# A hybrid streaming-encoder block on eight cores: the order of copies, exponentials and additions around two attentions

## The chip, the cores and the metric

The kernel runs on one Trainium2 chip, on all eight of its cores, as one program. Each core computes 128 of the 1024 rows of the output; nothing is exchanged between cores. The metric is the device time of the slowest core, in microseconds (us). Each core has TensorE (matrix products), VectorE (DVE), ScalarE (ACT), GpSimd (POOL) and SyncE (SP, which here only issues transfers). Engines run their own queues of instructions in order, and meet only at semaphores.

## The reference

One layer (DEPTH = 1) of a block with model width 1024 over 1024 tokens, in float32. Cut to what matters here:

```
u = rms(x) ; one projection u @ w_in gives the inputs of three mixers and their gates
A  sparse attention: 16 heads of 64 over the 256 best keys of each query (an indexer of 8 heads scores them)
     p = softmax(q . k / 8, not chosen keys at -inf) ; out = p @ v
B  sliding attention: 16 heads of 64, keys of this and the last chunk of 64, a learned sink per head
C  Mamba-2 scan: y = (C B^T * decay) x  +  C state * decay  +  skip
x = x + (sum_i sigmoid(g_i) * (mixer_i @ w_br_i)) @ w_out
x = x + cross attention to 256 memory tokens (4 heads of 256, QK-norm) @ wo
x = x + (silu(u @ w_gate) * (u @ w_up)) @ w_down         (inner width 2816)
```

## The kernel before

**Numbers in two parts.** Every weight product is done three times, with the operands split in a high part (rounded to the float format that TensorE reads fast) and a low part (the rest): high x high, high x low, low x high. ScalarE makes the high part of each weight chunk (line 1197, `round_chunks`), VectorE the low part (line 1629, `rest_chunks`), TensorE multiplies (line 656, `gemm`). Where one of these helpers stands in an engine's program sets when its chunk is ready for TensorE.

**The weight stream.** All weights lie in one stream of 200 chunks, mostly of 512 KB. SyncE fetches them in order into a ring of 7 buffers (`wraw`), with another 13 (`wffn`) for the last stage; a buffer is fetched anew once its low part is made. The split chunks (`wH`, `wL`) have a ring of 5 slots, so ScalarE may round chunk c once TensorE has used chunk c - 5. `round_past(name, less)` and `rest_past(name, less)` make all chunks up to 4 beyond the end of tile `name`, less `less`.

**Stages.** The order of work is written out by hand on each engine. After the projections and the scan come, in this order:

- *Sliding units* (8 units of two heads). TensorE: `b_scores(u)`, a product of gate0 or gate1 (`in_sliding`, 8 chunks), `b_values(u - 2)`, `b_turn(u - 1)` (transposes). VectorE: `b_max(u)` adds the mask and takes the maximum. ScalarE: `b_exp(u)`, two exponentials, and `b_copy(u - 1)`, which copies the transposed probabilities out of PSUM for `b_values`. Between them ScalarE rounds a chunk.
- *Sparse units* (16 heads). TensorE: `a_scores(u)` (4 products into banks 4 and 5, or 6 and 7), in the first 12 units a chunk of gate4, gate5 or swa0 (`in_sparse`) with the values of head u - 2 between its products, `a_turn(u - 1)`. VectorE: `a_max(u)` and one half of the copy, `a_copy(u - 1)` (line 1935); ScalarE: `a_exp(u)` (line 1454) and the other half (line 1461). `a_values(u)` on TensorE needs both halves. On VectorE `a_values(0)` (line 1945) scales the first 8 heads and so frees PSUM bank 0 for the next 8.
- *Decays*. `decays(n)`, n = 0 to 3, are 8 small products each in TensorE's trace (4 instructions in two passes) that spread the scan's sums; VectorE and ScalarE turn them into factors.
- *Branches*: swa1, dsa0, dsa1, then mem0 (keys of the memory), ssm0, ssm1, mem1, out0, out1, mem2, xq0, xq1, mem3. Behind dsa0 VectorE adds the skip (`y_tok`, line 2004), weighs the sliding branch (`merged`, in the trace `s_tok`, line 2008) and merges (`merge`, lines 1916 and 1919).
- *Cross query*: ScalarE copies each half of the product out of its bank (line 1566), which frees the bank for mem3; VectorE squares, sums and scales it.
- *Feed-forward*: 66 chunks.

A PSUM bank that several products use in turn is handed on by the semaphores `free` (`use_bank`, `free_of`): gate4 may begin only when gate1 has been read out by ScalarE.

Of the kernel before, what the change touches and what calls it, by code (L numbers as in the profile page):

```python
# [33 lines left out]
HEADS = 16  # L34
# [134 lines left out]
def build(nc, ap, out):  # L169
# [8 lines left out]
    with ctx:  # L178
# [468 lines left out]
        def _(pe):  # L647
# [279 lines left out]

            def b_turn(u):
                pe.wait_ge(b_e, 2 * u + 2)
                if u >= 2:  # L930
                    pe.wait_ge(b_cp, u - 1)
                turn_row(ps[:, 2 + u % 2, :], tmp[:, u % 2, :], 4).then_inc(b_t, 1)
# [14 lines left out]
            for u in range(PAIRS + 2):  # L947
                if u < PAIRS:
                    b_scores(u)
                if u == 2:  # L950
                    pe.wait_ge(m_g, MT)
                if u < len(in_sliding):
                    gemm(in_sliding[u][0], only=in_sliding[u][1])
# [16 lines left out]

            def a_scores(u):
                if u >= 2:
                    pe.wait_ge(a_mx0, u - 1)
                for half in range(2):
                    a = slice(half * 512, (half + 1) * 512)
                    dst = ps[:, 4 + 2 * (u % 2) + half, :]
                    mm(dst, dqs[:, u // 2, u % 2, :], kh[:, a], start=True, stop=False)
                    last = mm(dst, dqs[:, u // 2, u % 2, :], kl[:, a], start=False, stop=True)
                last.then_inc(a_s, 1)
# [47 lines left out]
            pe.wait_ge(b_mx0, HEADS)  # L1027
            for u in range(HEADS + 2):
# [3 lines left out]
                if u < HEADS:  # L1032
                    a_scores(u)
                values = a_values(u - 2) if u >= 2 else []
# [19 lines left out]
                if u == HEADS:  # L1054
                    pe.wait_ge(a_mx0, HEADS)
                    for n in range(3):
# [128 lines left out]
        def _(act):  # L1185
# [240 lines left out]
            for u in range(PAIRS + 1):  # L1426
                if u < PAIRS:
                    b_exp(u)
                if u >= 1:
# [40 lines left out]
            for u in range(HEADS + 1):  # L1470
                if 1 <= u <= len(in_sparse) and in_sparse[u - 1][1] == tiles[in_sparse[u - 1][0]][1] - 1:
                    read_sparse(in_sparse[u - 1][0])
                if u == 0:
                    rounded_set(1)
                if u < HEADS:
                    a_exp(u)
                if u >= 1:
# [31 lines left out]
            for i in range(3):  # L1509
                g_a = gates[:, i * D:(i + 1) * D]  # L1510
                act.activation(g_a, g_a, ACT.Sigmoid).then_inc(g_sig, 1)
                round_past("dsa0", max(1 - i, 0))
            nc.scalar.preload_act_table_set("natural_log_exp_and_others")
            round_past("dsa0")
# [46 lines left out]
            for i in range(2):  # L1561
                round_past(f"xq{i}")
# [5 lines left out]
                act.sem_inc(free_of(f"xq{i}"), 1)  # L1568
            act.wait_ge(c_q, 4)
# [48 lines left out]
        def _(dve):  # L1618
# [331 lines left out]
            for u in range(HEADS + 1):  # L1950
                if u < HEADS:
                    a_max(u)
                if u == 0:
                    rest_set(1)
                if u >= 1:
                    a_copy(u - 1)
                if u == HEADS // 2 + 1:
                    a_values(0)
# [41 lines left out]

            dve.wait_ge(d_off, GROUPS)
# [8 lines left out]
            rest_past("dsa0", 1)  # L2010
# [196 lines left out]
```

## Time and profile before

| | us |
|---|---|
| three timed runs | 624.08, 627.02, 627.41 (median 627.02) |
| the profiled execution | 625.5 |
| spans of its cores | 618.6 to 623.6 |
| busy on core 0: TensorE, VectorE, ScalarE, GpSimd | 596.6, 456.1, 414.4, 67.4 |
| chain that ended last: TensorE, VectorE, DMA, ScalarE | 76%, 13%, 5%, 4% |

The page is of core 0, the slowest. Busy time of TensorE runs from the start of a product to its modelled end and overlaps the next, so the place to look for lost time is a row's bracket: the idle time before it and its releaser. Three timed runs of the same kernel lie 3.3 us apart.

### The profile page before, as it was taken

What the parts mean: (1) busy time and instruction counts of PE and PEld (TensorE: products, weight loads), DVE (VectorE), ACT (ScalarE), POOL (GpSimd) and SP (SyncE); (2) the same over time, 40 slices, a digit from 0 to 9 for tenths busy, and PEclk for the clock granted to TensorE, in tenths of its full rate; (3) what the DMA queues carried; (4) which work ended last, traced back from release to release, by engine and by line L of the source; (5) the groups of instructions that cost most, each with busy time, mean ns of one, the idle gap of its engine ahead of it and who ended that gap; (6) DMA issues with size and microseconds to landing.
All of it is one profiled execution on the core that took longest, in us unless ns stands there. A gap on an engine that the chain in (4) does not pass through costs nothing.

```text
span 623.6 us, 8423 instructions; the slowest of 8 cores (618.6 to 623.6 us)
## 1 busy us (share of the span) xinstructions
PE 596.6 (96%) x3167; PEld 505.6 (81%) x3167; DVE 456.1 (73%) x531; ACT 414.4 (66%) x589; POOL 67.4 (11%) x168
## 2 busy tenths in 40 slices
PE   7989999999999999989899999989999899999996
PEld 7989987888888888779689888878868777788885
DVE  3775788553346499997766664899798858899994
ACT  5775566787757357969576554758547546977882
POOL 3111351232212001000031001000000000000000
PEclk9989999999999999999899999989999999999999
DMA  7843683311110019895132220668989857999960
GB/s 246 290 137 109 203 204 142 101 35 67 35 35 34 35 48 290 259 320 198 68 105 99 102 102 1 203 203 270 332 240 346 294 194 244 330 345 320 342 249 34
DMA packets 31848, 112.42 MB, mean 180 GB/s; under 512 B 3776, under 2 KB 4288, under 8 KB 31808
## 3 DMA queue, kind: packets, MB, share of 16 engines
q1 hardware_dynamic: 31808, 111.89, 54.9%
q8 instruction: 25, 0.41, 0.3%
q14 instruction: 15, 0.12, 0.1%
HBM read 111.35 MB, written 0.52 MB: 179 GB/s over the span
## 4 chain that ended last, share of the span: by engine, by line
PE 76%; DVE 13%; DMA 5%; ACT 4%; issue 2%; SPq 0%; DVEq 0%; ACTq 0%
PE ps L656 23%; PE ps L681 7%; PE ps L835 6%; PE ps L836 6%; PE ps L837 6%; DVE wL L1629 5%; PE ps L998 4%; DMA wraw<-in_wstream 3%; PE ps L859 2%; PE ps L701 2%; PE ps L703 2%; PE ps L702 2%; PE ps L1168 2%; PE ps L1169 2%; PE ps L1170 2%
## 5 line engine op out<-in xcount | busy, mean ns | idle before, releaser
L1629 DVE TENSOR_TENSOR wL<-wraw,wH 128x1024 fp32r<-128x1024 f32 x145 | 175.8, 1244 | 12.4 <-ACT wH L1197 10.3
L1197 ACT ACTIVATE wH<-wraw 128x1024 fp32r<-128x1024 f32 x151 | 155.5, 1054 | 26.4 <-PE ps L656 11.4
L1795 DVE SCALAR_TENSOR_TENSOR acc<-ps,pcol,acc 128x1023 f32<-128x1023 f32 (+5 forms) x36 | 41.3, 1148 | 59.4 <-ACT acc L1299 58.6
L835 PE MATMUL ps<-uH,wH 128*128 128x512 f32 x160 | 64.2, 401 | 0.6 <-DVE sc L1744 0.6
L837 PE MATMUL ps<-uH,wL 128*128 128x512 f32 x160 | 63.2, 395 | 0.0
L836 PE MATMUL ps<-uL,wH 128*128 128x512 f32 x160 | 63.2, 395 | 0.0
L656 PE MATMUL ps<-wH,a0H 128*128 128x512 f32 x128 | 52.7, 412 | 5.4 <-DVE wL L1629 3.9
L656 PE MATMUL ps<-wH,a1H 128*128 128x512 f32 (+1 forms) x144 | 56.3, 391 | 1.0 <-issue 0.7
L1629 DVE TENSOR_TENSOR wL<-wffn,wH 128x1024 fp32r<-128x1024 f32 x45 | 52.8, 1221 | 5.6 <-ACT wH L1197 4.0
L656 PE MATMUL ps<-wL,a1H 128*128 128x512 f32 (+1 forms) x144 | 55.4, 385 | 0.0
L656 PE MATMUL ps<-wH,a1L 128*128 128x512 f32 (+1 forms) x144 | 55.2, 383 | 0.0
L656 PE MATMUL ps<-wL,a0H 128*128 128x512 f32 x128 | 52.2, 408 | 0.0
L656 PE MATMUL ps<-wH,a0L 128*128 128x512 f32 x128 | 52.0, 406 | 0.0
L1197 ACT ACTIVATE wH<-wffn 128x1024 fp32r<-128x1024 f32 x45 | 46.5, 1058 | 8.2 <-PE ps L656 4.9
L998 PEld LDWEIGHTS ps<-kvt,pT 128*128 128x128 f32 x256 | 37.3, 191 | 9.4 <-ACT pT L1461 5.8
L1340 ACT ACTIVATE counted<-sc,small 128x1024 f32<-128x1024 f32 x31 | 38.3, 1235 | 5.8 <-POOL small L578 5.6
L998 PE MATMUL ps<-kvt,pT 128*128 128x64 f32 x256 | 35.8, 264 | 3.6 <-ACT pT L1461 2.1
L835 PEld LDWEIGHTS ps<-uH,wH 128*128 128x128 f32 x160 | 30.0, 188 | 8.0 <-DVE sc L1744 1.0
L837 PEld LDWEIGHTS ps<-uH,wL 128*128 128x128 f32 x160 | 30.0, 188 | 7.3
L836 PEld LDWEIGHTS ps<-uL,wH 128*128 128x128 f32 x160 | 30.0, 188 | 7.0
L656 PEld LDWEIGHTS ps<-wH,a0H 128*128 128x128 f32 x128 | 24.5, 191 | 12.1 <-DVE wL L1629 4.8
L1454 ACT ACTIVATE tmp<-tmp,small 128x1024 f32<-128x1024 f32 x16 | 19.9, 1242 | 21.6 <-DVE small L1929 21.6
(323 smaller groups left out, 1264.3 us busy)
## 6 DMA issues: line engine op xcount, KB each, us to landing
wraw<-in_wstream SPq DMA_DIRECT2D x151, 512.0 KB, 6.0
wffn<-in_wstream SPq DMA_DIRECT2D x45, 512.0 KB, 12.9
xin<-in_x_win SPq DMA_DIRECT2D x4, 512.0 KB, 9.2
wraw<-in_wstream SPq DMA_DIRECT2D x4, 344.0 KB, 9.5
kvt<-in_x_win SPq DMA_DIRECT2D x2, 512.0 KB, 8.9
sc<-in_x_win SPq DMA_DIRECT2D x2, 512.0 KB, 8.2
mtok<-in_mem SPq DMA_DIRECT2D x2, 512.0 KB, 10.3
sc<-in_bar SPq DMA_DIRECT2D x1, 512.0 KB, 5.4
```

Of the source, the lines that this page charges most:

```text
L656: done = mm(*args, **kwargs)
L681: last = turn(dst[:, k * P:(k + 1) * P], src[:, k * P:(k + 1) * P], ident[:, :])
L701: mm(dst, uH[:, b, k, :], cH[:, k, :], start=(k == 0), stop=False)
L835: mm(dst, w, uH[:, b0:b1, k, :], start=(k == 0), stop=False)
L836: mm(dst, w, uL[:, b0:b1, k, :], start=False, stop=False)
L837: last = mm(dst, wl, uH[:, b0:b1, k, :], start=False, stop=(k == KT - 1))
L998: ins = mm(ps[:, bank_no(f"dv{half}"), o:o + HD], pT[:, u % 2, b * P:(b + 1) * P], kvt[:, b, HD:2 * HD], start=(b == 0), stop=(b == NB - 1))
L1197: act.activation(hi, src, ACT.Copy).then_inc(w_hi, 1)
L1340: act.activation(counted[:, :], sc[:, :], ACT.Sign, scale=sm_(TNEG), bias=sm_(TMAG), accum_out=sm_(TSUM))\
L1454: act.activation(tmp[:, u % 2, :], tmp[:, u % 2, :], ACT.Exp, bias=sm_(DNEG + u), scale=sm_(N_Q + u), accum_out=sm_(DSUM + u))\
L1629: dve.tensor_tensor(lo, src, hi.bitcast(F32), ALU.subtract).then_inc(w_lo_d, 1)
L1795: dve.scalar_tensor_tensor(out=acc[:, t % 2, a + back:S], in0=conv_out(t)[:, 0:S - a - back], scalar=col(CW + tap * XC + j), in1=acc[:, t ...
```

## The change

Ten edits, none of which changes what is computed:

- TensorE: `a_scores` takes the halves it does; sparse head 0 is scored in the two last steps of the sliding loop, one half each, ahead of the values there. In the sliding loop the gate product comes ahead of the wait for `m_g`. `decays(0)` comes ahead of the values of head 14.
- ScalarE: `b_copy(0)` ahead of `b_exp(1)`; `a_copy(u - 1)` ahead of `a_exp(u)` in unit 1 and from unit 12 on; two chunks (mem0) rounded ahead of the table load behind the sigmoids; the second half of the cross query copied one chunk sooner.
- VectorE: `a_values(0)` ahead of `a_copy(8)`; the low part of dsa1's chunk 2 ahead of the skip's addition, that of chunk 3 ahead of `merge(0)`.

```diff
+            def a_scores(u, halves=(0, 1)):
+                if u >= 2:
+                    pe.wait_ge(a_mx0, u - 1)
+                for half in halves:
...
+                if 1 in halves:
+                    last.then_inc(a_s, 1)
...
             for u in range(PAIRS + 2):
                 if u < PAIRS:
                     b_scores(u)
+                if u < len(in_sliding):
+                    gemm(in_sliding[u][0], only=in_sliding[u][1])
+                if u == PAIRS:
+                    pe.wait_ge(b_mx0, HEADS)
+                if u >= PAIRS:
+                    a_scores(0, (u - PAIRS,))
                 if u == 2:
                     pe.wait_ge(m_g, MT)
-                if u < len(in_sliding):
-                    gemm(in_sliding[u][0], only=in_sliding[u][1])
...
-            pe.wait_ge(b_mx0, HEADS)
             for u in range(HEADS + 2):
...
-                if u < HEADS:
+                if 1 <= u < HEADS:
                     a_scores(u)
+                if u == HEADS:
+                    pe.wait_ge(a_mx0, HEADS)
+                    decays(0)
...
                 if u == HEADS:
-                    pe.wait_ge(a_mx0, HEADS)
-                    for n in range(3):
+                    for n in range(1, 3):
                         decays(n)
...
             for u in range(PAIRS + 1):
+                if u == 1:
+                    b_copy(0)
                 if u < PAIRS:
                     b_exp(u)
-                if u >= 1:
+                if u >= 2:
                     b_copy(u - 1)
...
+                copy_first = u == 1 or u >= len(in_sparse)
+                if copy_first:
+                    a_copy(u - 1)
                 if u < HEADS:
                     a_exp(u)
-                if u >= 1:
+                if u >= 1 and not copy_first:
                     a_copy(u - 1)
...
+            round_past("dsa0")
+            round_past("dsa1", 2)
             nc.scalar.preload_act_table_set("natural_log_exp_and_others")
-            round_past("dsa0")
             round_past("dsa1")
...
             for i in range(2):
-                round_past(f"xq{i}")
+                round_past(f"xq{i}", i)
                 done(act, f"xq{i}")
...
+            round_past("xq1")
             act.wait_ge(c_q, 4)
...
+                if u == HEADS // 2 + 1:
+                    a_values(0)
                 if u >= 1:
                     a_copy(u - 1)
-                if u == HEADS // 2 + 1:
-                    a_values(0)
...
+            rest_past("dsa0", 1)
             dve.wait_ge(d_off, GROUPS)
...
-            rest_past("dsa0", 1)
+            rest_past("dsa0")
             merge(0, "dsa", 0, 0)
```

## Rows read from the trace of the kernel before

**Rows 1.** Spans of the cores with the mean granted clock of TensorE, slowest core.
```profile
core 0: 623.6 us, clock 0.989
core 1: 619.3 us, clock 0.999
```

**Rows 2.** Timeline, TensorE, core 0: start, length, engine, line, operation, idle before it.
```profile
276.92 0.50 PE L656 MATMUL ps<-wH,a0H 128*128 128x512 f32 x1 [0.93 <-DVE xkT L1849]
...
435.72 0.39 PE L910 MATMUL ps<-wH,mH 128*128 128x512 f32 x1
```

**Rows 3.** Timeline, ScalarE, core 0, sliding unit 1, first exponential.
```profile
277.71 0.60 ACT L1418 ACTIVATE tmp<-tmp,small 128x256 f32<-128x256 f32 x1 [2.12 <-DVE small L1866]
```

**Rows 4.** Waits of TensorE, core 0: released by what; us in all, times, longest.
```profile
PE ps L940 <- ACT pT L1424: 2.3, 3, 1.0
```

**Rows 5.** Chain of waits in order of time: start, length, six products of a chunk.
```profile
281.55 1.40 PE ps L656 x6
```

**Rows 6.** Timelines of ScalarE and VectorE, core 0, at the end of the sliding units.
```profile
300.60 0.59 ACT L1368 ACTIVATE gates<-ps 128x512 f32<-128x512 f32 x1
...
301.57 1.29 DVE L1893 TENSOR_TENSOR y_tok<-ps,small 128x512 f32<-128x512 f32 x2 [0.37 <-PE ps L940]
```

**Rows 7.** Windows, core 0: stretch, length, busy PE, PEld, DVE, ACT, POOL; clock; DMA, GB/s.
```profile
299.50:303.50 4.00, 3.79 (x14) 3.35 (x15) 1.80 (x5) 1.69 (x4) 0.00 (x0) 0.57 0.00 0
409.00:413.00 4.00, 4.00 (x13) 3.14 (x13) 4.00 (x4) 1.38 (x2) 0.00 (x0) 0.57 0.84 208
```

**Rows 8.** Windows, core 4, early sparse units.
```profile
312.50:316.50 4.00, 4.00 (x20) 3.85 (x20) 0.01 (x1) 0.89 (x3) 0.00 (x0) 0.57 0.17 68
```

**Rows 9.** Timeline, TensorE, core 1: the same two products as in rows 2.
```profile
274.96 0.50 PE L656 MATMUL ps<-wH,a0H 128*128 128x512 f32 x1 [0.93 <-DVE xkT L1849]
...
431.61 0.39 PE L910 MATMUL ps<-wH,mH 128*128 128x512 f32 x1
```

**Rows 10.** Timelines of TensorE, ScalarE and VectorE, core 0, sparse unit 2.
```profile
311.59 0.43 PE L998 MATMUL ps<-kvt,pT 128*128 128x64 f32 x2 [1.61 <-ACT pT L1461]
...
309.72 1.24 ACT L1454 ACTIVATE tmp<-tmp,small 128x1024 f32<-128x1024 f32 x1 [2.18 <-DVE small L1929]
...
309.61 0.68 DVE L1935 COPY pT<-ps 128x512 f32<-128x512 f32 x1
```

**Rows 11.** Timeline, TensorE, core 0, later sparse units and decays.
```profile
352.27 0.41 PE L998 MATMUL ps<-kvt,pT 128*128 128x64 f32 x2 [0.60 <-DVEq L1948]
...
366.35 2.00 PE L998 MATMUL ps<-kvt,pT 128*128 128x64 f32 x16 [0.50 <-ACT pT L1461]
...
377.56 1.97 PE L998 MATMUL ps<-kvt,pT 128*128 128x64 f32 x16 [0.87 <-DVE pT L1935]
...
380.25 2.84 PE L1010 MATMUL ps<-tri,dts 128*128 128x128 f32 x24
```

**Rows 12.** Timelines of TensorE and VectorE, core 0, dsa1.
```profile
407.34 0.51 PE L656 MATMUL ps<-wH,a0H 128*128 128x512 f32 x1 [2.14 <-DVE wL L1629]
...
403.67 1.23 DVE L2004 TENSOR_TENSOR y_tok<-xk,q_tok 128x1024 f32<-128x1024 f32 x1
...
406.06 1.23 DVE L1629 TENSOR_TENSOR wL<-wraw,wH 128x1024 fp32r<-128x1024 f32 x1
```

**Rows 13.** Timelines of TensorE and ScalarE, core 0, cross query.
```profile
488.78 0.51 PE L910 MATMUL ps<-wH,mH 128*128 128x512 f32 x1 [1.35 <-ACTq L1568]
...
487.05 1.06 ACT L1197 ACTIVATE wH<-wraw 128x1024 fp32r<-128x1024 f32 x1 [0.61 <-DMA wraw<-in_wstream]
```

**Rows 14.** Windows, core 0, later stages, columns as in rows 7.
```profile
424.00:484.00 60.00, 58.84 (x268) 47.15 (x267) 53.17 (x53) 38.53 (x47) 0.00 (x0) 1.00 0.94 303
524.00:600.00 76.00, 75.27 (x336) 61.53 (x337) 68.41 (x64) 64.32 (x70) 0.00 (x0) 1.00 1.00 333
600.00:612.00 12.00, 12.00 (x80) 10.92 (x79) 11.06 (x12) 9.74 (x11) 0.00 (x0) 1.00 0.26 105
```

**Rows 15.** Timeline, ScalarE, core 0, last weight copy.
```profile
611.49 1.07 ACT L1197 ACTIVATE wH<-wffn 128x1024 fp32r<-128x1024 f32 x1 [0.32 <-PE ps L1170]
```

More of the change, by code:

```diff
@@ L926, in b_scores @@
                 last.then_inc(b_s, 1)
+            def a_scores(u, halves=(0, 1)):
+                if u >= 2:
+                    pe.wait_ge(a_mx0, u - 1)
+                for half in halves:
+                    a = slice(half * 512, (half + 1) * 512)
+                    dst = ps[:, 4 + 2 * (u % 2) + half, :]
+                    mm(dst, dqs[:, u // 2, u % 2, :], kh[:, a], start=True, stop=False)
+                    last = mm(dst, dqs[:, u // 2, u % 2, :], kl[:, a], start=False, stop=True)
+                if 1 in halves:
+                    last.then_inc(a_s, 1)
             def b_turn(u):
@@ L968, in from_set @@
                             ready={0: (st_lo, 2 * (s - 1) + 1), 4: (st_lo, 2 * (s - 1) + 2)})
[L971 to L979, printed above, removed]
             def a_turn(u):
```

## The prediction

> **What bounds the kernel now.** I read the view of spans and clocks first, then TensorE's timeline for its idle stretches, then the timelines of ScalarE and VectorE around each, and last the windows with clock and DMA. The slowest core takes 623.6 us [rows 1]; the run that was profiled took 625.5 us, 1.9 more, and the median of the three timed runs is 627.02, 1.5 above it. The reader is to see that TensorE is nearly always at work, and that what is left to win is a list of short waits, each with its releaser. The change touches ten of them on core 0: 0.93 at the start of the sliding units [rows 2], three for the sliding copy, 2.3 in all and the longest 1.0, one of them there too and two of 0.7 at their end [rows 4], 1.61 in sparse unit 2, 0.60, 0.50 and 0.87 later [rows 10, 11], 2.14 in dsa1 [rows 12], and 1.35 in the cross query [rows 13]: 10.3 us.
>
> A second loss follows from the first. In two stretches of 4 us the granted clock is 0.57, that is about 3.4 us at the 1.2 GHz level, and both come right after waits: one covers the last sliding values, the first sparse scores and the gate product, the other dsa1 and mem0 [rows 7]. Core 4 has one after the sparse wait too [rows 8]. Core 1, with a mean clock of 0.999 [rows 1], has none of them: from the same sliding product (276.92 against 274.96) to the first mem1 product (435.72 against 431.61) core 0 falls behind by 4.11 - 1.96 = 2.15 us [rows 2, 9]. So two low stretches cost 2.15 together, not 2 x 1.7, since part of each lies over waits that are there anyhow.
>
> **The change part by part.** All on core 0, cumulated: each part's gain moves everything behind it, because the engines follow TensorE there.
>
> 1. *Copy ahead of exponential, sliding unit 1; weight product ahead of the wait for m_g.* ScalarE sits idle for 2.12 us before the exponential at 277.71, and the copy of unit 0 stands behind it [rows 3]. It moves into that idle time. The gate product of unit 2 (6 products, 1.40 us [rows 5]) no longer waits for the memory gain (0.93): it runs from about 275.9 to 277.2 instead of 276.9 to 278.6, the memory gain is complete by then, and the values follow at once, their own wait of 1.0 gone too [rows 4]. But the turn behind them needs the exponential of unit 1, which ends at 278.9 as before, and in the next unit the copy is again behind an exponential: values(1) start at 281.7 instead of 282.8. So 1.1 us of the 0.93 + 0.96; bounds 0 and 1.9.
>
> 2. *Sparse scores of head 0 in the sliding tail.* They cost 4 products of 1.40 / 6 = 0.23 us at full clock [rows 5], 1.0 with the start, and go into the two waits of 0.7 [rows 4], one half each (0.46). Banks 4 and 5 are free: VectorE's last maximum is done before 295. What comes next after the last sliding values is gate4, which needs gate1's bank. ScalarE frees it with the copy that begins at 300.60 [rows 6], and nothing hurries that one. At full clock the values end near 300.6 and gate4 can start at 301.25: of the 1.0 us there stay 0.4. The stationary turn behind it needs VectorE's scaled output, which begins at 301.57 only because the values end late [rows 6]; in the new order it ends about when gate4 does. Bounds 0 and 1.0.
>
> 3. *Copy ahead of exponential, sparse unit 1.* TensorE waits 1.61 us until 311.59 for ScalarE's copy, which stood behind the exponential of 1.24 us at 309.72; VectorE's half of the same copy runs 309.61 to 310.29 [rows 10]. Afterwards that half is last: product near 310.4, gain 1.2. Bounds 0 and 1.6. The exponential isn't delayed, its maximum comes at 309.7 anyway.
>
> 4. *a_values(0) ahead of a_copy on VectorE in unit 9.* The wait of 0.60 for the bank goes; VectorE idles there and the inputs are complete before the turn that its copy waits for. Gain 0.6, bounds 0 and 0.6.
>
> 5. *Copy first from unit 12 on.* The wait of 0.50 at 366.35 goes [rows 11]. The exponentials start up to 1.1 us later, since ScalarE now waits for the turn first. Chain: turn, copy 0.6, exponential 1.24, handoffs, some 2.1 us; beside it TensorE has scores 0.95 and values 1.84 = 2.8. 0.7 us of cover per unit. Gain 0.5; if the cover were gone, the excess would count in each of four units.
>
> 6. *decays(0) ahead.* The 24 small products take 2.84 us, 8 of them 0.9; they move into the wait of 0.87 [rows 11]. Gain 0.9, bounds 0 and 0.9.
>
> 7. *Low parts ahead of additions.* VectorE works without a pause from 403.67 (y_tok 1.14, merged 1.25) to the low part at 406.06 that TensorE waits for until 407.34 [rows 12]. Ahead of both additions it is ready at 404.8, before TensorE comes (405.0). But the next one (dsa1, chunk 3) now comes behind both additions, at about 408.4, while TensorE wants it at 407.3; and mem0's first comes behind merge(0), at 411.0, while TensorE wants it at 409.8. So 2.14 becomes 1.1 + 1.2: mem0 begins about 0.4 earlier on a core without a low clock, and VectorE, whose sum of work is the same, comes no sooner with what ssm0 needs. I count 0; bounds -0.5 and +0.5. Moving ScalarE's two weight copies ahead of its table load is hidden: TensorE wants neither before 410.
>
> 8. *Cross query copied sooner.* On core 0 the copy stands behind the weight copy of 487.05, and TensorE waits 1.35 for the bank that it frees [rows 13]. It now comes at 486.4, behind the weight copy before, and the wait goes; the query's own chain on VectorE begins as much sooner and adds 0.2. 1.6 us. On cores whose weights come earlier it gives nothing: bounds 0 and 1.7.
>
> 9. *The clock.* With 4 large products in the tail and a wait of 0.5 instead of 1.61 in unit 2 the low stretches near 300 and 313 should go; near 409 TensorE has its 6 products between two short waits, and I expect that one gone on most cores. Gain 2.1 on core 0, bounds 0 and 3.4.
>
> Sum on core 0: 1.1 + 0.4 + 1.2 + 0.6 + 0.5 + 0.9 = 4.7 on every core, + 1.6 + 2.1 = 8.4: span 615.2. The slowest core need not be the same, and some core will keep or find a low stretch; for that I add 1.3, about one of them less its overlap: 616.5. With 1.9 around the span 618.4, with the 1.5 between profile and median 619.9.
>
> Core 0 has low stretches behind the very waits behind which core 1 has none. The Trainium skill (TensorE: Matmul & The Clock Gate, Part 1: The HAM clock gate) says that the chip looks at activity in a free-running way, not reset by the kernel's start, so that one kernel meets it differently from run to run; the two cores agree with it. By it the new waits of 1.1 and 1.2 are drawn anew on each of eight cores, and the slowest keeps its low stretches: the second case below.
>
> **Rivals.** *The slowest core keeps its low clock.* For it: core 4 has a stretch that core 0 hasn't [rows 8], and there are new waits at 407 and 410. Against: the tail and unit 2 lose most of their idle time. Then only the 4.7 stay, and perhaps 0.5 of the cross query: 627.0 - 4.7 = 622.3.
>
> *The transfers hold the gain back.* From 424 to 484 the DMA is 0.94 busy at 303 GB/s; a 512 KB chunk then takes 1.7 us, while TensorE eats one in 1.4 [rows 14]. If this stream started no sooner, all that was won before 424 would be waited off at xq, and only the cross query's part stay: 625.4. Against: the queue's transfers are let go by VectorE's low parts, which move with TensorE.
>
> *Slower: the last stage becomes DMA-bound.* From 524 to 600 the DMA is at 1.00 and 333 GB/s (1.57 us a chunk against 1.4 eaten), so the lead shrinks; yet no wait for it stands there. The eight cores now come closer together, and if a shared memory then gives less, the 66 chunks cost from the point where the lead is used up. After 600 the DMA moves 105 GB/s x 12 us = 1.3 MB more, so it is done near 604 [rows 14]; ScalarE takes the last chunk at 611.5 [rows 15]. That is 7 us of lead over 66 chunks, 0.11 us each: from 1.68 us a chunk the end waits for the DMA, and each further 0.01 us is 0.66. To lose the whole 7.1 of the forecast it takes 1.79 us a chunk, and at 1.83 it is 630. Nothing in the rows speaks for so much.
>
> *The change doesn't do what it says:* ScalarE's exponentials in units 12 to 15 become the wait (part 5). At 0.5 us beyond the cover it takes 2 of the 8: 622.
>
> **How the numbers follow.** Forecast 0.57 (619.9, its own range 617.5 to 621.6); low clock kept 0.20 (622.3); transfers 0.09 (625.4); late exponentials 0.05 (622); slower 0.04 (630); more than I see, because small waits go that I left alone, 0.05 (616). About 0.5% (3.1 us, below 623.9) is what a measurement can tell from no change. Faster: 0.57 + 0.20 + 0.05 + 0.05 less 0.02 = 0.85; same 0.11; slower 0.04. Range 616.5 to 623.4: it takes in the two middle cases and the upper bounds of parts 1 to 4, and leaves out the rest.
>
> **What would show it.** In the changed profile: no wait before the second sliding values but one of about 0.5 in the next unit; scores at L977's products between the last two values, and 0.4 to 0.6 idle ahead of gate4; a wait near 0.5 in sparse unit 2, released by VectorE; none at the former 352, 366 and 377; two waits of about 1.1 where there was one of 2.14; none for L1568; granted clock 1.00 in those stretches on most cores. Wrong would be: waits of TensorE for ScalarE's exponentials in the last sparse units, waits for wraw or wffn behind 470, or a clock below 1 on the slowest core in the same three places.

## The result, and the profile after

The changed kernel takes 618.12 us (median of six runs, 617.18 the lowest) beside 627.21 us for the kernel before: a ratio of 0.9859, 95% interval 0.9832 to 0.9886. The forecast was 619.9 us with 616.5 to 623.4. In some runs a group of four cores has a clearly lower clock and the time is longer (646 and 690 us in two of the six here); the medians count such runs, which moves none below 623 us by more than 0.4 us, and the ratios leave them out.

Spans and mean granted clock of four of the cores, changed kernel; core 7 is the slowest, core 6 the fastest of the eight:

```profile
core 0: 614.8 us, clock 0.997
core 1: 613.7 us, clock 0.999
...
core 6: 612.5 us, clock 0.999
core 7: 616.1 us, clock 0.994
```

Core 0 went from 623.6 to 614.8 and core 1 from 619.3 to 613.7 [rows 1]. The cores before lay 5.0 us apart and now lie 3.6 apart.

Busy time of each engine, changed kernel, from the page:

```profile
PE 593.4 (96%) x3167; PEld 502.6 (82%) x3167; DVE 456.0 (74%) x531; ACT 414.4 (67%) x589; POOL 67.5 (11%) x168
```

As many products as before and the same work on VectorE and ScalarE: only waits and clock changed. TensorE's own busy time fell by 3.2 us (596.6 to 593.4) although it does the same products. That goes with the clock (0.989 and 0.994), since a product at half speed is busy for longer: on core 3 of the first experiment below the same score product is busy for 0.63 us at 300.9, at half speed, and for 0.40 at 306.2, behind it. The figure compares two different cores.

Waits of TensorE from 270 to 470 us (waited for, us in all, times, longest). Core 2 is shown because it was nearly free of low clock in both kernels. Before:

```profile
PE ps L656 <- DVE wL L1629: 3.0, 3, 2.1
...
PE ps L998 <- ACT pT L1461: 2.1, 2, 1.6
...
PE ps L656 <- DVE a1L L1907: 0.5, 1, 0.5
```

After:

```profile
PE ps L656 <- DVE wL L1642: 1.7, 3, 0.8
PE ps L910 <- DVE wL L1642: 1.0, 1, 1.0
PE ps L681 <- ACT tmp L1424: 0.8, 1, 0.8
PE ps L656 <- DVE a1L L1920: 0.6, 1, 0.6
PE ps L951 <- ACT pT L1430: 0.4, 2, 0.2
PE ps L656 <- ACT gates L1374: 0.4, 1, 0.4
PE ps L1003 <- issue: 0.4, 1, 0.4
```

The rows left out of the first are the sliding copy of [rows 4] and the waits of 0.9, 0.9 and 0.6 of [rows 2, 11]. 10.3 us of waits in all became 5.3, so 5.0 us are gone on a core that had hardly any clock to win. Line numbers moved: 1629 is now 1642, 940 is 951, 998 is 1003.

To see where a gain arises without the noise of a core's start, I give times from **the mark**, the start of the transposes of the sliding stage in TensorE's timeline. The mark and two later milestones, the scan's state products and mem0's first product, core 2, before:

```profile
261.37 1.04 PE L681 MATMUL ps<-ident,s_tok 128*128 128x128 f32 x8
...
388.22 1.88 PE L1069 MATMUL ps<-xin,bc 128*128 128x512 f32 x4
408.54 0.40 PE L910 MATMUL ps<-wH,mH 128*128 128x512 f32 x1
```

and after:

```profile
261.99 1.03 PE L681 MATMUL ps<-ident,s_tok 128*128 128x128 f32 x8
...
384.00 1.88 PE L1075 MATMUL ps<-xin,bc 128*128 128x512 f32 x4
...
403.93 0.47 PE L910 MATMUL ps<-wH,mH 128*128 128x512 f32 x1 [1.00 <-DVE wL L1642]
```

Differences of such rows, on cores without low clock (the two ends are read off in the same way for all milestones):

| us after the mark | cores 1 to 3 before | after | core 0 before | cores 4, 7 before |
|---|---|---|---|---|
| second values of the sliding stage | 20.14 | 19.0 | 20.14 | 20.1 |
| transposes behind gate4 | 40.4 | 39.1 | 41.97 | 42.0 |
| state products | 126.9 | 122.05 | 128.45 | 130.1 |
| mem0 | 147.2 | 142.0 | 150.06 | 151.7 |

After, all eight cores agree within 0.15 us at each of the last three. Before, they were up to 4.6 us apart at mem0. From here on I also use the lengths between two milestones, since a core can be up to 0.6 us off already at the second values, ahead of the part in question. The sparse stage (transposes behind gate4 to state products) took 86.5 us before on the five cores without low clock there and takes 83.0 on all eight after: 3.5 us less.

The kernel before also prices its low stretches. A core with one near 300 needs 21.8 us from the second values to the transposes where the others need 20.3; a core with one near 312 needs 88.1 us for the sparse stage and not 86.5; a core with one near 409 has mem1 44.6 us behind the state products and not 44.0. So the first two cost 1.6 us each and the last 0.65: of the 2.15 us that the prediction gave to both of core 0's, most was the first one.

### The profile page after: what moved, and what is told of

It is laid out like the page before. It is cut to its first block, busy times and chain, and to the rows that moved or that the text cites. A ratio compares the mean times of both kernels' runs of the same rounds, so it can differ in the third digit from the quotient of the medians.

```text
span 616.1 us, 8423 instructions; the slowest of 8 cores (612.5 to 616.1 us)
## 1 busy us (share of the span) xinstructions
PE 593.4 (96%) x3167; PEld 502.6 (82%) x3167; DVE 456.0 (74%) x531; ACT 414.4 (67%) x589; POOL 67.5 (11%) x168
## 4 chain that ended last, share of the span: by engine, by line
PE 76%; DVE 12%; ACT 5%; DMA 4%; issue 2%; SPq 0%; DVEq 0%; ACTq 0%
PE ps L656 24%; PE ps L681 7%; PE ps L835 6%; PE ps L837 6%; PE ps L836 6%; DVE wL L1642 5%; PE ps L1003 4%; DMA wraw<-in_wstream 2%; PE ps L859 2%; ACT wH L1203 2%; PE ps L701 2%; PE ps L702 2%; PE ps L703 2%; PE ps L1174 2%; PE ps L1176 2%
## 5 line engine op out<-in xcount | busy, mean ns | idle before, releaser
L656 PE MATMUL ps<-wH,a1H 128*128 128x512 f32 (+1 forms) x144 | 56.6, 393 | 2.8 <-ACT xv L1571 1.2
L656 PEld LDWEIGHTS ps<-wH,a1H 128*128 128x128 f32 x144 | 27.1, 188 | 8.9 <-issue 2.8
```

Source lines behind the costliest of these rows:

```text
L656: done = mm(*args, **kwargs)
```

## The experiments

The first four ran together on one chip, which I call the first, with the kernel before beside them (627.27 us). The changed kernel was not among them: its time is that of the result, taken beside 627.21 us, so the two sets meet in their ratios to the kernel before. Only the ratio of the fourth stands clear of the changed kernel's interval; for the other three the milestones carry the argument.

### Scores of head 0 back behind the sliding values

```
-                if u == PAIRS:
-                    pe.wait_ge(b_mx0, HEADS)
-                if u >= PAIRS:
-                    a_scores(0, (u - PAIRS,))
...
+            pe.wait_ge(b_mx0, HEADS)
             for u in range(HEADS + 2):
...
-                if 1 <= u < HEADS:
+                if u < HEADS:
                     a_scores(u)
```

> The changed kernel with one part undone: the four score products of sparse head 0 stand again behind the last sliding values. Theory A (the part pays twice: 0.2 to 0.4 us of TensorE's order on every core, and the clock): from the transposes of the memory tokens to the next sliding-to-sparse turn (L681 on y_tok) cores without a low stretch need 0.2 to 0.4 us more than in the changed kernel (39.1), and on two to five of the eight cores the granted clock falls to the lower level again near 299 to 303, which costs these another 1.5 us; the slowest core is 0.5 to 2 us longer. Rival B (only the order counts, the low stretch near 300 went for another reason, the earlier sliding copy): no core has a low stretch near 300, and the time is within 0.5 us of the changed kernel. Rival C (the part did nothing): all cores as before.

Measured: 619.75 us, ratio to before 0.9871 (0.9845 to 0.9897). On six cores the transposes behind gate4 begin a little later than the 39.1 of the changed kernel (39.35 to 39.4 on four of them, so 0.25; counted from the second values, 0.3 on the mean of the six). On cores 3 and 5 they begin at 42.8 and 42.1, as TensorE fell to half speed: counted from the second values, 2.8 us more than on the other six. Core 3, its two waits in TensorE's timeline:

```profile
296.37 1.10 PE L951 MATMUL ps<-skv,pT 128*128 128x64 f32 x8 [0.69 <-ACT pT L1427]
298.60 1.93 PE L951 MATMUL ps<-skv,pT 128*128 128x64 f32 x8 [0.69 <-ACT pT L1427]
```

and its windows, columns as in [rows 7]:

```profile
298.50:302.00 3.50, 3.40 (x12) 3.11 (x13) 1.72 (x4) 1.58 (x4) 0.00 (x0) 0.52 0.03 9
302.00:305.50 3.50, 3.50 (x11) 2.72 (x11) 1.45 (x3) 0.00 (x0) 0.00 (x0) 0.50 0.00 0
306.00:310.00 4.00, 4.00 (x24) 3.38 (x23) 3.60 (x6) 2.64 (x5) 0.00 (x0) 1.00 0.04 3
```

The first theory holds: the move itself is worth 0.25 us, less than the 0.4 of the sum, and it also keeps the clock, at a dearer price than the 1.5 us expected. In the ten profiles of kernels that keep the scores in the tail no core is at half speed near 300 us. Two waits of 0.69 us came ahead of 7 us at the 1.2 GHz level on this core; on core 2 of the same kernel the same two waits came ahead of none.

### Low parts back behind the additions

```
-            rest_past("dsa0", 1)
             dve.wait_ge(d_off, GROUPS)
...
-            rest_past("dsa0")
+            rest_past("dsa0", 1)
             merge(0, "dsa", 0, 0)
```

> The changed kernel with VectorE's two low parts back behind the two additions (the part 7 of the prediction undone, ScalarE's two weight copies left ahead of the table load). Theory A (VectorE's sum of work sets the pace there): one wait of 2.1 us instead of 0.9 + 1.0, mem0 begins 0.3 to 0.5 us later, but mem1 begins at the same time as in the changed kernel within 0.2 us on cores without a low stretch; some cores have the low clock again near 404 to 410 and these begin mem1 0.6 us later. Time 0 to 0.8 us more than the changed kernel. Rival B (the wait counts in full): mem1 and the end 0.4 us or more later on every core. Rival C (the low stretch counts in full): 1.7 us on the cores that have it.

Measured: 618.92 us, ratio 0.986 (0.9834 to 0.9885), against 0.9859 for the changed kernel: the times alone can't tell the two apart. The traces can. All eight cores have the one wait again, here core 2, and all eight fall to half speed at its end or behind it, core 0 for 7 us:

```profile
401.52 0.50 PE L656 MATMUL ps<-wH,a0H 128*128 128x512 f32 x1 [2.12 <-DVE wL L1642]
```

Windows of core 0, same kernel:

```profile
400.00:403.50 3.50, 3.50 (x13) 3.12 (x13) 3.35 (x5) 1.66 (x2) 0.00 (x0) 0.50 0.46 150
403.50:407.00 3.50, 3.50 (x11) 2.70 (x11) 3.50 (x4) 1.06 (x1) 0.00 (x0) 0.60 0.79 303
```

Mem0 begins at 143.7 instead of 142.0 (core 0: 145.1), but mem1 only at 166.75 instead of 165.95 (core 0: 168.1). Half of the 1.7 us is given back there, in all likelihood because VectorE gets ahead with its low parts while TensorE runs slowly. So this part is worth 0.8 us at mem1, and 2.2 on core 0, and is what keeps the clock near 400.

How much of that is the order and how much the clock, the kernel before tells, which has the same wait and on four cores no low stretch near 409:

| us behind the state products | changed | before, cores 1, 2, 3, 6 | before, cores 0, 4, 5, 7 | this version, cores 1 to 7 |
|---|---|---|---|---|
| low stretch there | none | none | 3.5 us | 3.5 us |
| mem0 | 19.9 | 20.3 | 21.6 | 21.6 |
| mem1 | 43.85 | 44.0 | 44.6 to 44.7 | 44.6 to 44.75 |

The order alone is worth 0.4 us at mem0 and 0.1 at mem1; the rest is the clock. The last two columns agree, although this version keeps ScalarE's two weight copies ahead of the table load and the kernel before does not: that move, which no run undoes by itself, changes neither milestone.

### Cross query copied later again

```
-                round_past(f"xq{i}", i)
+                round_past(f"xq{i}")
```

> The changed kernel with the second half of the cross query copied again behind all chunks of mem3. Theory A (it pays only where the chunks of mem3 arrive late): from mem1's first product to the query's turn the changed kernel needs 55.7 to 55.9 us on seven cores; undone, one to four cores need 1.0 to 2.2 us more, with a wait of TensorE for the bank that L1566's copy frees, the others nothing. The slowest core is 0 to 2 us longer. Rival B (the copy was late everywhere): all cores 1 us or more longer. Rival C (the gain of 2.2 us on core 0 came from transfers that were earlier, not from the order): no core is longer.

Measured: 620.42 us, ratio 0.9878 (0.9839 to 0.9918). From mem1 to the transposes of the cross query it takes 56.6 to 58.3 us, against 55.7 to 57.2 in the changed kernel: longer on each of the eight cores, by 0.8 to 2.4 us. Four cores lose 1.1 to 2.4 us, as the first theory has it, but the other four lose 0.8 to 0.9 where it has nothing. Core 0 and core 2:

```profile
481.35 0.50 PE L910 MATMUL ps<-wH,mH 128*128 128x512 f32 x1 [1.24 <-ACTq L1580]
486.16 1.09 PE L681 MATMUL ps<-ident,q_tok 128*128 128x128 f32 x8 [0.34 <-DVE q_tok L2098]
```
```profile
479.55 0.50 PE L910 MATMUL ps<-wH,mH 128*128 128x512 f32 x1 [0.20 <-ACTq L1580]
484.36 1.09 PE L681 MATMUL ps<-ident,q_tok 128*128 128x128 f32 x8 [0.34 <-DVE q_tok L2098]
```

The wait for the bank has its old size on core 0 (1.35 in [rows 13]). The prediction gave cores with early weights nothing; core 2 gains 0.76 us, of which the trace shows 0.20 and 0.34 as waits, neither of them there in the changed kernel. So with the other parts in place the order there counts on every core.

### Copies behind the exponentials again in the sparse stage

```
-                copy_first = u == 1 or u >= len(in_sparse)
+                copy_first = False
```

> The changed kernel with the copies of the sparse units behind the exponentials again, in unit 1 and from unit 12 on. Theory A: the waits of 1.61 us in unit 2 and of 0.50 and 0.87 us late come back less what VectorE's half and the moved decays already took: 1.2 + 0.5 = 1.7 us later at the scan's state product (L1069) on every core, and the low clock near 312 comes back on one to four cores with up to 1.7 us more. Time 1.7 to 3.5 us more than the changed kernel. Rival B (the clock is safe once the tail is filled): 1.7 us and no low stretch. Rival C (with the copy first the late exponentials cost what it gained in the last units): only 1.2 us.

Measured: 622.31 us, ratio 0.9917 (0.9891 to 0.9942). This is the dearest part, dearer than the 1.7 to 3.5 us expected. The state products begin at 124.2 instead of 122.05 on cores 0, 2 and 5, but 0.3 of that is there at the transposes already (39.4 instead of 39.1), ahead of anything that this version changes. The sparse stage itself, core 2:

```profile
302.34 1.04 PE L681 MATMUL ps<-ident,y_tok 128*128 128x128 f32 x8
...
387.13 1.88 PE L1075 MATMUL ps<-xin,bc 128*128 128x512 f32 x4
```

It takes 84.8 us here, 84.8 to 84.9 on cores 0, 3 and 5 too, where the changed kernel has 83.0: 1.8 us. Core 7 takes 86.4, cores 1, 4 and 6 take 88.4 to 88.7, as the clock falls behind the wait of 1.6. Waits of core 2 and windows of core 1:

```profile
PE ps L1003 <- ACT pT L1469: 2.1, 2, 1.6
```
```profile
310.00:313.00 3.00, 3.00 (x13) 2.71 (x13) 0.00 (x0) 1.12 (x2) 0.00 (x0) 0.50 0.37 146
313.00:316.50 3.50, 3.50 (x15) 3.11 (x15) 1.51 (x2) 1.51 (x3) 0.00 (x0) 0.50 0.00 0
```

Parts 3 and 5 of the prediction (1.2 + 0.5) measured 1.8 us without the clock, 3.4 with 3.5 us of half speed, and 5.4 to 5.7 with 7 us of it. The waits add up to 2.1 us, 0.4 of the first of which the changed kernel keeps.

The next four ran on another chip, which takes 645.32 us for the kernel before. There every core is granted less for most of the time from some point on, 128 us after the mark on most and 163 on the others, shown here by the windows of core 0 of the last of the four:

```profile
300.00:400.00 100.00, 99.58 (x663) 87.63 (x662) 71.02 (x118) 64.37 (x94) 9.63 (x4) 0.99 0.32 102
...
560.00:600.00 40.00, 40.00 (x158) 33.25 (x157) 32.55 (x30) 28.35 (x29) 0.00 (x0) 0.81 1.00 332
```

The times of these four lie within 2 us of each other and have no ratio with an interval, so they rank nothing. I read the milestones ahead of that point, which agree with the first chip's within 0.6 us, and mem0, which three of the four have 19.9 us behind the state products, as the changed kernel has on the first chip.

### Sliding copy and gate product back in their old places

```
-                if u == 1:
-                    b_copy(0)
                 if u < PAIRS:
                     b_exp(u)
-                if u >= 2:
+                if u >= 1:
                     b_copy(u - 1)
...
                 if u == 2:
                     pe.wait_ge(m_g, MT)
+                if u < len(in_sliding):
+                    gemm(in_sliding[u][0], only=in_sliding[u][1])
```

> The changed kernel with its first part undone: in the sliding attention ScalarE's copy of unit 0 stands behind the exponential of unit 1 again, and the gate's product of each unit behind TensorE's wait for the memory's gained copy. Theory (the page's wait was one chain of ScalarE work, 1.1 us of it removed): TensorE's second values product of the sliding attention begins 20.1 us after its first turning product again instead of 19.0 us, every later milestone is 1.1 us later, and the median goes from 618.1 to 619.2 us, plus what the clock adds on single cores (a wait of 1.6 to 2.1 us comes back some 12 us into a stretch of full speed; before the change core 0, 4, 6 and 7 had a stretch at half speed of 3.5 us near 299 to 303 us: 1.5 to 1.9 us more on such a core). Rival (the wait would have been absorbed later, at the gate's bank or the sparse units): later milestones stay where the changed kernel has them, time 618.1 to 618.4 us.

Measured, on cores 0 to 3: second values at 20.3 us, transposes behind gate4 at 40.3, state products at 123.3, each some 1.1 us later than in the kernels beside it that keep the part and change nothing ahead of the milestone (19.2, 39.3, 122.2). The median is 637.59, beside 637.26 and 636.9 for two others, so its time says little. The part is worth 1.1 us and none of it is absorbed up to the state products. Its waits, core 2:

```profile
278.56 0.50 PE L656 MATMUL ps<-wH,a0H 128*128 128x512 f32 x1 [0.43 <-DVE xkT L1860]
281.17 1.11 PE L951 MATMUL ps<-skv,pT 128*128 128x64 f32 x8 [0.95 <-ACT pT L1430]
```

The wait for the memory gain is 0.43 here and not 0.93 [rows 2], that for the copy 0.95. No core of this kernel had a stretch at half speed near 300 us, where cores 0, 4, 6 and 7 of the kernel before had one. So it isn't this part that decides on the clock there; with the scores put back it was lost on two cores.

### First half scaled later, first decays later

```
-                if u == HEADS // 2 + 1:
-                    a_values(0)
                 if u >= 1:
                     a_copy(u - 1)
+                if u == HEADS // 2 + 1:
+                    a_values(0)
...
-                if u == HEADS:
-                    pe.wait_ge(a_mx0, HEADS)
-                    decays(0)
```

> The changed kernel with two parts of the sparse stage undone: VectorE scales the first half of the sparse output behind its copy of unit 8 again, and TensorE's first decay product stands behind the last products of the sparse stage again. Theory (both waits on the path): the decay and state products begin 1.4 to 1.5 us later (0.6 for the scaling, 0.9 for the decays; 123.5 us after the sliding anchor instead of 122.05 us), and the median is 619.5 us. Rival (both were waits behind another that ended as late): 122.1 to 122.6 us and 618.1 to 618.6 us. With the copy undone (measured 2.1 us at the same milestone) this should add up to the 3.5 us by which the sparse stage became shorter.

Measured: 637.26 us; state products at 124.0 instead of 122.2 on cores 0 to 3. The sparse stage takes 84.7 us on all eight cores instead of 83.0, so 1.7 us; the two waits, core 2:

```profile
349.06 0.41 PE L1003 MATMUL ps<-kvt,pT 128*128 128x64 f32 x2 [0.60 <-DVEq L1959]
...
373.76 1.97 PE L1003 MATMUL ps<-kvt,pT 128*128 128x64 f32 x16 [0.88 <-DVE pT L1946]
```

Both waits come back as read in [rows 11], 1.48 in all, and some 0.2 us beside them. With the 1.8 us of the copies this makes 3.5, which is just what the changed kernel took off the stage: the four parts add up, and none of them covers for another.

### The gating product on GpSimd

```
-            dve.wait_ge(g_sig, 2)
-            read_out(dve, "swa0", "swa1")
-            dve.tensor_tensor(merged[:, :], merged[:, :], gates[:, D:2 * D], ALU.mult).then_inc(g_swa, 1)
...
+            def weigh_sliding():
+                pool.wait_ge(g_sig, 2)
+                read_out(pool, "swa0", "swa1")
+                pool.tensor_tensor(merged[:, :], merged[:, :], gates[:, D:2 * D], ALU.mult).then_inc(g_swa, 1)
```

> The changed kernel, with the product of the sliding output and its gates made by GpSimd, which is idle there, instead of VectorE, where it takes 1.22 us right ahead of the gating of the sparse output. Theory (VectorE's sum of work paces TensorE between the state products and the memory product, so the order of low parts could only move the wait and not remove it): the two waits for low parts, 0.9 and 1.0 us, shrink by 1.2 us together, the memory's first product begins 140.8 us after the anchor instead of 142.0, and of this 0.9 to 1.2 us reach the end: 617.0 us. Rival (VectorE is not the pace; the low parts wait for ScalarE's rounding or the bank): milestone and time stay, 618.1 us. Second rival: GpSimd's product comes later than VectorE's gating wants it, or slows VectorE while it runs, and TensorE's wait grows: 618.5 us or more.

VectorE makes the next low part ahead of its wait for GpSimd's product. Measured: 636.9 us, and mem0 20.6 us behind the state products where the other three of this chip have 19.9. The second rival is right. GpSimd's and VectorE's timelines, core 2:

```profile
397.78 2.37 POOL L638 TENSOR_TENSOR s_tok<-s_tok,gates 128x1024 f32<-128x1024 f32 x1 [26.46 <-ACT gates L1527]
```
```profile
398.09 3.14 DVE L1647 TENSOR_TENSOR wL<-wraw,wH 128x1024 fp32r<-128x1024 f32 x1
```

VectorE's low part took 3.14 us instead of 1.22, and the same within 0.02 us on all eight cores. It began while GpSimd's product ran and ended 1.1 us after it: VectorE lost 1.9 us where 1.2 were to be saved. The Trainium skill (SBUF — State Buffer, SBUF: two separate sides) calls the port pair of the two engines "an exclusive lock, not a bandwidth split", held for a whole instruction, where VectorE's has two inputs in SBUF; the row agrees, for GpSimd began at 397.78 and the low part, begun at 398.09, needed about its usual time from the end of GpSimd's product (400.15) on. Whether VectorE's sum of work is the pace here stays open by this run; that a further 0.7 us of VectorE's time moved mem0 by 0.7 speaks for it.

### The second gate read out one unit sooner

```
+                if u == PAIRS:
+                    gate(1)
+                    act.wait_ge(b_fin, 1)
+                    act.activation(sm_(BSNK, HEADS), sm_(BSNK, HEADS), ACT.Exp).then_inc(b_fin, 1)
                 if u >= 2:
                     b_copy(u - 1)
...
-            act.wait_ge(b_fin, 1)
-            act.activation(sm_(BSNK, HEADS), sm_(BSNK, HEADS), ACT.Exp).then_inc(b_fin, 1)
             round_past("gate1")
-            gate(1)
```

> The changed kernel, with ScalarE reading out the second gate and making the sliding sink's exponential one unit sooner, ahead of its last copy of the sliding attention, so that the bank which the next gate's product waits for (0.4 us) is free sooner. Theory (that wait is what is left of the tail): the wait goes, the transposes behind the tail begin 0.2 to 0.4 us sooner (38.7 to 38.9 us after the anchor instead of 39.1), and all of it reaches the end: 617.8 us. Rival (the copy that is now later is what the last values wait for): the wait appears at the last sliding values, 0.6 us, and the time is 618.1 to 618.4 us.

Measured: 635.64 us, the lowest of these four, though nothing can be read from that; the wait of 0.4 for the bank is gone, the transposes begin at 38.8 instead of 39.3 and the state products at 121.85 instead of 122.2 (cores 0 to 3). The wait for the last values stays at 0.2.

Against the changed kernel itself, on a third chip, four runs of the changed kernel and five of this version (638.66 us for the kernel before):

> The changed kernel as it is, run beside the version that frees the gate's bank sooner, so that the two have the same chip and the same runs of the kernel before. Its milestones should be those of its first profile on every core without a stretch of low clock (gate's transposes 39.1 us after the anchor, state products 122.05, memory's first product 142.0, second 165.95), and its ratio to the kernel before 0.986 whatever the chip, if the gain is of waits that every chip has; a chip that grants less clock in the second half would shrink the ratio's gain only in proportion.

> The version with the second gate read out one unit sooner, for its time beside the changed kernel. Its transposes began 38.8 us after the anchor instead of 39.1 to 39.3 us, and its state products 121.85 instead of 122.2 us. Theory (nothing behind takes the 0.35 us back, TensorE being the pace to the end): median 0.3 to 0.4 us below the changed kernel's. Rival (the cross stage's weights, late on one or two cores, set the slowest core): no difference, as TensorE only waits longer there.

Measured: the changed kernel 630.24 us, ratio 0.9876 (0.9859 to 0.9893); this version 631.12 us, ratio 0.9881 (0.986 to 0.9901). Its milestones are some 0.3 us ahead (core 4: transposes 38.77 against 39.10, state products 121.88 against 122.07, mem0 141.80 against 141.99) and its time isn't. So the rival's outcome, no difference, stands, but its reason is not borne out: from about 424 us on the clock of this chip's cores is below 1 in both, and the slowest core is one of those with the least of it. From 524 to 600 us core 2 was granted 0.86 in the changed kernel; on the first chip all eight cores had 1.00 there. The Trainium skill (TensorE: Matmul & The Clock Gate, Seeing it yourself) describes a limiter that takes a die to 13/16 of the clock, 0.81, while three or more of its cores run dense products; 0.81 is what four cores of the second chip showed from 560 to 600 us, the other four 0.87. The first chip doesn't agree: its eight cores ran the same dense products at 1.00. What takes up the 0.3 us is not shown, and neither is that this version beats the changed kernel.

The gain itself held on the third chip: 8.4 us, beside the 9.1 of the result.

## Why the prediction was right, and where it missed

**The common parts, 4.7 us: measured 4.85** on cores without low clock, up to the state products (126.9 to 122.05).

- *Part 1* (1.1): 1.14 in the changed kernel and 1.1 undone. The rows of this section are of core 0 where no other is named. As forecast, the wait moved to the next turn, for the exponential of unit 1, and is larger than the 0.5 that I named:

```profile
279.72 0.66 PE L681 MATMUL ps<-ident,tmp 128*128 128x128 f32 x4 [0.84 <-ACT tmp L1424]
```

The product now runs ahead of the wait for the memory gain, and the values follow it with no wait.

- *Part 2* (0.4): 0.25. The scores stand between the values, each followed by 0.22 of idle time, and gate4 waits for ScalarE's copy of gate1, 0.43, as forecast:

```profile
298.75 0.40 PE L935 MATMUL ps<-kl,dqs 128*128 128x512 f32 x1
299.37 1.10 PE L951 MATMUL ps<-skv,pT 128*128 128x64 f32 x8 [0.22 <-ACT pT L1430]
300.90 0.50 PE L656 MATMUL ps<-wH,a0H 128*128 128x512 f32 x1 [0.43 <-ACT gates L1374]
```

From the second values to the transposes the kernel before needed 20.3 us at full clock, the changed one 20.1, and with the scores put back 20.35 to 20.4. The sum took the waits of 0.7 as filled; 0.22 of each stays.

- *Parts 3 and 5* (1.7): 1.8 undone. In sparse unit 2 the wait fell to 0.42, which the trace puts to issue and not to VectorE. No core shows the late exponentials of the fourth rival: TensorE has no wait for them in the last sparse units.

```profile
308.15 0.41 PE L1003 MATMUL ps<-kvt,pT 128*128 128x64 f32 x2 [0.42 <-issue]
```

- *Parts 4 and 6* (1.5): 1.7 undone. Their waits are gone, and the 24 small products [rows 11] now come as 8 and 16, at 371.63 and 375.36.

- *Part 7* (2.14 becomes 1.1 + 1.2, mem0 0.4 sooner, nothing in the end): 2.1 became 0.8 and 1.0. Mem0 gained 0.35 us beyond the state products (147.2 to 142.0, less 4.85), and at mem1 0.3 of it was given back (170.9 to 165.95: 4.95 in all). The mechanism was as put. So the order by itself is worth 0.1, beside the 0 of the sum. Its larger share is that it keeps the clock near 400: undone, it costs 0.8 us at mem1. The prediction had that in part 9, as an expectation.

```profile
402.57 0.50 PE L656 MATMUL ps<-wH,a0H 128*128 128x512 f32 x1 [0.81 <-DVE wL L1642]
405.24 0.47 PE L910 MATMUL ps<-wH,mH 128*128 128x512 f32 x1 [1.00 <-DVE wL L1642]
```

**The cross query.** Forecast 1.6 on core 0 and nothing on cores with early weights. From mem1 to the query's transposes core 0 went from 57.9 to 55.7 us, 2.2, and core 1 won 1.7; cores 2 and 3 won only 0.1 to 0.3, and cores 5 and 7 lost 0.6 and 0.2. Set against the kernel before, "nothing on cores whose weights come earlier" thus held within 0.6 us. But undoing the part costs cores 2 and 3 0.8 and 1.5. The wrong step was to price the part at the pace of the kernel before. With the other parts made and this one not, the stretch is longer than it was before the change, by 0.5 and 1.4 us on these cores, so that much of the gain would have been lost there. A likely cause is that the weights come later against TensorE than before, but that is not shown. For it: ScalarE's waits for the stream from 440 to 492 us were 0.6 us in two on core 3 of the kernel before, are 1.6 in five in the changed one, and with this part undone

```profile
ACT wH L1203 <- DMA wraw<-in_wstream: 3.1, 9, 0.9
```

Against it: on core 2 these waits are 1.2, 1.0 and 2.2 us in the three kernels, so no longer in the changed one than before. The rival of the transfers does hold in small on core 7:

```profile
469.16 0.50 PE L656 MATMUL ps<-wH,a1H 128*128 128x512 f32 x1 [1.21 <-ACT xv L1571]
```

ScalarE's own row there shows why it was late:

```profile
467.47 1.06 ACT L1203 ACTIVATE wH<-wraw 128x1024 fp32r<-128x1024 f32 x1 [2.33 <-DMA wraw<-in_wstream]
```

ScalarE waits for the stream once more at 470.8, 1.1 us, which the prediction had named as a sign against it. That is the slowest core's 1.2 us; the rival's whole 4.7 us didn't come. For the last stage the trace shows no wait for a transfer, at 0.95 and 320 GB/s on core 0, so its slower rival found no ground either.

**The clock.** The Trainium skill (TensorE: Matmul & The Clock Gate, Part 1: The HAM clock gate), cited in the prediction, has the chip look at activity in a free-running way, so that one kernel meets it differently. The traces agree, as the same two waits of 0.69 us took the clock from two cores of eight. The second case, which the prediction drew from it, didn't come. Forecast 2.1 on core 0, and one low stretch kept or found by some core (the 1.3 added to the span). Core 0 went from 173.1 to 165.85 at mem1, 7.2 us, and the cores without low clock 4.95, so the clock gave 2.3. Core 0's windows after, the stretches of [rows 7] and of the sparse wait among them:

```profile
297.00:303.00 6.00, 5.22 (x34) 4.37 (x35) 3.53 (x6) 3.15 (x6) 0.00 (x0) 1.00 0.27 87
305.00:311.00 6.00, 5.58 (x37) 4.66 (x36) 5.50 (x9) 3.58 (x7) 0.00 (x0) 1.00 0.41 120
400.00:410.00 10.00, 8.18 (x38) 6.21 (x37) 9.82 (x11) 4.46 (x5) 0.00 (x0) 1.00 0.64 176
```

No core has a low stretch between 45 us and TensorE's last product any more, where before five of eight (0, 4, 5, 6 and 7) had one or more between 297 and 413. In this kernel's runs of 617 and 618 us the cores' mean clocks are 0.993 to 1.000. The rival that the slowest core keeps its low clock, given 0.20, is refuted: new waits of 0.8 and 1.0 stand in the third window at full clock. Each of the three places answers to one part, as the undone ones showed: the scores for the one near 300 (two cores of eight), the copy for that near 312 (four), the low parts for that near 405 (eight).

**The size missed.** Forecast 619.9, measured 618.12: 1.8 us too high. Span on core 0 615.2 forecast, 614.8 measured. That is closer than the parts deserve: from the mark to the query's transposes core 0 gained 9.4 us and not 8.4 (0.15 more in the common parts, 0.1 in part 7, 0.6 in the cross query, 0.2 in the clock), and its mark came 0.7 us later than before, ahead of every edit. Slowest core 616.5 forecast, 616.1 measured, which is luck: the 1.3 us were put in for a low stretch, and what stands there is core 7's late weights. 1.9 around the span, 1.9 measured (617.99 for the profiled run). The term that failed is the last, 1.5 us between the profiled run and the median. I took it over as if it were a constant of the measurement. It was scatter, and of the low stretches as far as the runs tell: six runs of the kernel before beside the first experiments lie between 625.83 and 628.99 (the six beside the result between 624.08 and 628.32), their slowest cores with a mean clock of 0.984 to 0.989; those of the changed kernel lie between 617.18 and 618.47, with 0.993 or 0.994, and its profiled run 0.13 below its median. With the stretches gone, most of the scatter went too.

## What to carry to other kernels

Price a short wait of TensorE twice: once by its length, and once by the low clock that can follow it, which in these runs fell on other cores each time. On eight cores the slowest draws worst, so the same waits of 2.1 us cost one core 1.8 us and another 5.7, and the slowest core gained 7.5 us where the fastest gained 6.1. Price a late edit at the pace that the earlier edits give: the cross query's part was worth nothing on cores 2 and 3 by the kernel before and 0.8 and 1.5 us in the new one. Measure a part from a milestone right ahead of it: counted from the mark, the copies seemed to cost 0.3 us too much. And before moving work to an idle engine, look at whether the two hold each other up.

## What the runs showed of the hardware

- Between 297 and 413 us half speed lasted 3.5 us at a time in the kernel before. With parts undone it lasted 7 us on some cores, behind waits no longer than before: two of 0.69 us on two cores of eight, one of 1.6 on three (3.5 us on a fourth), one of 2.1 on one core of eight (3.5 us on the other seven).
- 3.5 us of it cost 1.6 us near 300 and near 312, and 0.65 at mem1 near 409.
- GpSimd's product of 2.37 us held VectorE's low part up until it ended: 3.14 us instead of 1.22.
- Three chips gave the same kernel 627, 639 and 645 us. Up to the state products the milestones of the changed kernel, and on the second chip of the version with GpSimd's product, agreed within 0.6 us; the difference lies behind, where the other two granted 0.82 to 0.89 of the clock from 524 to 600 us.
